# The compressed branch of an attention: one matrix of values for two heads, high and low parts of the probabilities in one operand

## The edit

The transposed compressed probabilities of one group fill 64 partitions, 4 heads by 16 positions. Before, the 128 partitions held two groups at full precision, and each head had an f32 matmul with a matrix of its own. Now the 128 partitions hold one group twice: its high part on partitions 0 to 63, written by ScalarE, and its low part on 64 to 127, written by VectorE. The values stand as matrices of 128 columns, 64 for each head of a pair, in a high and a low part, and repeated on both halves of the partitions. Two rounded matmuls with such matrices, high and low, give both heads of the pair; they are put behind the other matmuls of `values`. For it the compressed values are now computed once for 64 rows, in the bank of the compressed keys, split in high and low there, and replicated over the partitions by four matmuls with 0/1 rows. VectorE masks the result in four instructions for the four groups.

```diff
-        vcx = sb("vcx", [P, 2, 8, DH])
+        vw = sb("vw", [P, 2, GROUPS, 4, DH], F32R)
...
-        hidk_hi, hidk_lo = cmpr[:, 0:128], cmpr[:, 128:256]
-        hidv_hi, hidv_lo = cmpr[:, 256:768], cmpr[:, 768:1280]
+        hid_hl = [cmpr[:, 0:256], cmpr[:, 256:512]]
+        v_hl = cmpr[0:64, 512:640]
+        rep_rows = cmpr[0:64, 640:1152]
+        cp_hl = cmpr[:, 0:1024].rearrange("p (v e s) -> p v e s", v=2, e=2)
...
 # ScalarE
                 if i == HEAD0 + 2:
                     u = USE["pcT"]
                     sc.wait_ge(pcT_done, 1)
-                    sc.activation(pcT[:, :, :].rearrange("p a s -> p (a s)"), acc(u)[:, :], ACT.Copy).then_inc(acc_free[u % 4], 1)
+                    for e in range(2):
+                        sc.activation(cp_hl[0:64, :, e, :], acc(u)[64 * e:64 * e + 64, :].rearrange("p (v s) -> p v s", v=2),
+                                      ACT.Copy).then_inc(cp_hi, 1)
...
                 if i == W1 + 2:
-                    sc.activation(hidk_hi, misc(m)[:, 0:128], ACT.Copy).then_inc(hid_hi, 1)
-                    sc.activation(hidv_hi.rearrange("p (c j n) -> p c j n", c=8, j=4),
-                                  misc(m)[:, 128:256].rearrange("p (c n) -> p c n", c=8).unsqueeze(2)
-                                  .broadcast_to([P, 8, 4, 16]), ACT.Copy).then_inc(hid_hi, 1)
+                    sc.activation(hid_hl[0], misc(m)[:, 0:256], ACT.Copy).then_inc(hid_hi, 1)
+                    sc.activation(rep_rows.rearrange("p (g j n) -> p g j n", g=GROUPS, j=8),
+                                  ident[0:64, 0:64].rearrange("p (g n) -> p g n", g=GROUPS).unsqueeze(2)
+                                  .broadcast_to([64, GROUPS, 8, 16]), ACT.Copy).then_inc(rep_ready, 1)
                 if i == W1 + 3:
                     sc.wait_ge(misc_done, misc_count(MISC["kcn"]))
+                    sc.activation(v_hl[:, 0:64], misc(MISC["kcn"])[0:64, 64:128], ACT.Copy).then_inc(v_hi, 1)
...
 # VectorE
+                if h == 2:
+                    u = USE["pcT"]
+                    for e in range(2):
+                        ve.wait_ge(cp_hi, e + 1)
+                        ins = ve.scalar_tensor_tensor(out=cp_hl[64:128, :, e, :],
+                                                      in0=acc(u)[64 * e:64 * e + 64, :].rearrange("p (v s) -> p v s", v=2),
+                                                      scalar=1.0, in1=f(cp_hl[0:64, :, e, :]), op0=ALU.mult, op1=ALU.subtract)
+                    ins.then_inc(acc_free[u % 4], 1)
...
                 if i == FIRST["vv"] + 1:
                     m = MISC["vrep"]
+                    link(ve.tensor_tensor(bd[:, 0:4], bd[:, 0:4], bd[:, 4:8], ALU.add))
                     ve.wait_ge(misc_done, misc_count(m))
-                    for hf in range(2):
-                        ins = ve.tensor_tensor(vcx[:, hf, :, :], misc(m)[:, hf * DH:(hf + 1) * DH].unsqueeze(1).broadcast_to([P, 8, DH]),
-                                               bd[:, :].unsqueeze(2).broadcast_to([P, 8, DH]), ALU.mult)
+                    ghd = misc(m)[:, :].rearrange("p (g x d) -> p g x d", g=GROUPS, x=2)
+                    for g in range(GROUPS):
+                        ins = ve.tensor_tensor(vw[:, :, g, :, :], ghd[:, g, :, :].unsqueeze(2).broadcast_to([P, 2, 4, DH]),
+                                               bd[:, 0:4].unsqueeze(1).unsqueeze(3).broadcast_to([P, 2, 4, DH]), ALU.mult)
                     ins.then_inc(misc_free[m % 4], 1)
...
                 if i == FIRST["qb"] + 2:
                     sums(NORM_Q1, 5)
                     ve.wait_ge(squares, 8)
+                    ve.tensor_tensor(v_hl[:, 64:128], misc(MISC["kcn"])[0:64, 64:128], f(v_hl[:, 0:64]), ALU.subtract).then_inc(v_lo, 1)
...
                 if i == W1 + 2:
-                    ve.wait_ge(hid_hi, 2)
-                    ve.tensor_tensor(hidk_lo, misc(m)[:, 0:128], f(hidk_hi), ALU.subtract)
-                    ve.tensor_tensor(hidv_lo.rearrange("p (c j n) -> p c j n", c=8, j=4),
-                                     misc(m)[:, 128:256].rearrange("p (c n) -> p c n", c=8).unsqueeze(2)
-                                     .broadcast_to([P, 8, 4, 16]),
-                                     f(hidv_hi).rearrange("p (c j n) -> p c j n", c=8, j=4),
-                                     ALU.subtract).then_inc(misc_free[m % 4], 1)
+                    ve.wait_ge(hid_hi, 1)
+                    ve.tensor_tensor(hid_hl[1], misc(m)[:, 0:256], f(hid_hl[0]), ALU.subtract).then_inc(misc_free[m % 4], 1)
...
 # TensorE, values(pair)
-                if pair == 0:
-                    u = USE["pcT"]
-                    wait_misc_read(pe, MISC["vrep"])
-                    pe.wait_ge(acc_free[u % 4], u // 4 + 1)
                 for b in range(2):
                     for e in range(2):
                         pe.matmul(o[e], v_sb[:, 0, b * S + g * DH:b * S + (g + 1) * DH], pTa[e][:, b * S:(b + 1) * S],
-                                  start=b == 0, stop=False)
-                for e in range(2):
-                    h = 2 * pair + e
-                    pe.matmul(o[e], vcx[:, h // 8, h % 8, :], pcT[:, h // 8, :], start=False, stop=True)
+                                  start=b == 0, stop=b == 1)
                 for b in range(2):
                     for e in range(2):
-                        ins = pe.matmul(o[e][:, P:S], v_sb[:, 1, b * S + g * DH:b * S + (g + 1) * DH], pTb[e][:, b * P:(b + 1) * P],
-                                        start=False, stop=True, skip_group_check=True)
+                        pe.matmul(o[e][:, P:S], v_sb[:, 1, b * S + g * DH:b * S + (g + 1) * DH], pTb[e][:, b * P:(b + 1) * P],
+                                  start=False, stop=True, skip_group_check=True)
+                if pair == 0:
+                    u = USE["pcT"]
+                    wait_misc_read(pe, MISC["vrep"])
+                    pe.wait_ge(acc_free[u % 4], u // 4 + 1)
+                for x in range(2):
+                    w = vw[:, x, g, 2 * (pair % 2):2 * (pair % 2) + 2, :].rearrange("p j d -> p (j d)")
+                    ins = pe.matmul(o_bank, w, cp_hl[:, g // 2, g % 2, :], start=False, stop=x == 1, skip_group_check=True)
                 ins.then_inc(o_done, 1)
...
 # TensorE, the compressed keys and values
                 if i == W1 + 2:
...
+                    for c in range(2):
+                        w = slice(W2V - W2K + 64 * c, W2V - W2K + 64 * c + 64)
+                        l = slice(128 + 64 * c, 128 + 64 * c + 64)
+                        ins = three(misc(m)[0:64, 64:128], hid_hl[0][:, l], hid_hl[1][:, l], sw_hi[:, w], sw_lo[:, w], c == 0, c == 1)
                     ins.then_inc(misc_done, 1)
...
                 if i == W1 + 3:
                     m = MISC["vrep"]
                     wait_misc_free(pe, m)
-                    for hf in range(2):
-                        for c in range(2):
-                            w = slice(W2V + 64 * c, W2V + 64 * c + 64)
-                            l = slice(256 * c + P * hf, 256 * c + P * (hf + 1))
-                            ins = three(misc(m)[:, DH * hf:DH * (hf + 1)], hidv_hi[:, l], hidv_lo[:, l], sw_hi[:, w], sw_lo[:, w],
-                                        c == 0, c == 1)
+                    pe.wait_ge(v_lo, 1)
+                    pe.wait_ge(rep_ready, 1)
+                    for g in range(GROUPS):
+                        ins = pe.matmul(misc(m)[:, g * P:(g + 1) * P], rep_rows[:, g * P:(g + 1) * P], v_hl, start=True, stop=True)
                     ins.then_inc(misc_done, 1)
```

More of the change, by code:

```diff
@@ L111, in hybrid_layer @@
         pbuf = sb("pbuf", [P, 768 + 2 * 768])
-        vcx = sb("vcx", [P, 2, 8, DH])
+        with nc.sbuf_tensor("asq2", [P, 1024], F32) as asq2:
+            pass
+        vw = sb("vw", [P, 2, GROUPS, 4, DH], F32R)
         pcT = sb("pcT", [P, 2, S])
@@ L115, in hybrid_layer @@
         cmpr = sb("cmpr", [P, 1280 + 128], F32R)
-        sw_hi = sb("sw_hi", [P, NSMALL], F32R)
-        sw_lo = sb("sw_lo", [P, NSMALL], F32R)
+        sw_hi = sb("sw_hi", [P, NSMALL - W2K], F32R)
+        sw_lo = sb("sw_lo", [P, NSMALL - W2K], F32R)
         prm = sb("prm", [P, NPRM])
@@ L152, in hybrid_layer @@
         Dr = xs[:, :, :].rearrange("p t (m s) -> p (t m) s", s=S)
-        asq = [(vcx[:, :, :, :].rearrange("p a b d -> p (a b d)").rearrange("p (m s) -> p m s", s=S), 0, 4),
+        asq = [(asq2[:, :].rearrange("p (m s) -> p m s", s=S), 0, 4),
                (pcT[:, :, :], 4, 6), (asq3[:, :].rearrange("p (m s) -> p m s", s=S), 6, 8)]
@@ L225, in hybrid_layer @@
         sq_summed = sem("sq_summed")
-        hid_hi = sem("hid_hi")
+        hid_hi, rep_ready, v_hi, v_lo = sem("hid_hi"), sem("rep_ready"), sem("v_hi"), sem("v_lo")
+        cp_hi = sem("cp_hi")
         c_copied = sem("c_copied")
@@ L404, in _ @@
             sc.activation(ng_hl[:, :, 0:48], smraw[:, 0:384].rearrange("p (k n) -> p k n", k=KC), ACT.Copy)
-            sc.activation(sw_hi[:, 384:], smraw[:, 384:], ACT.Copy).then_inc(small_hi, 1)
```

(34 more changed lines are left out.)

## The computation

```python
def compress(kv, pos, w1, w2):
    ...
    return jax.nn.gelu(blk @ w1) @ w2

vc = compress(kvs(z_vc), cmp_pos_v[l], cmp_v_w1[l], cmp_v_w2[l])
...
s_c = jnp.einsum('bqgjd,bcgd->bqgjc', qb, kc) * scale
p_c = masked_softmax(s_c, mask_c)
o_c = jnp.einsum('bqgjc,bcgd->bqgjd', p_c.astype(vc.dtype), vc)
...
o = gb[:, :, 0] * o_c + gb[:, :, 1] * o_s + gb[:, :, 2] * o_w
```

## Baseline

| | |
|---|---|
| time, median of 3 runs | 483.09 us (482.84 to 483.18) |
| profiled execution, span | 481.4 us |
| TensorE matmuls busy (PE) | 475.2 us, 99% |
| VectorE busy (DVE) | 354.7 us, 74% |
| ScalarE busy (ACT) | 280.3 us, 58% |
| TensorE on the chain that ended last | 98% |
| granted TensorE clock | 1.000 |

### One profiled run, no edit

How to read it: one execution, slowest core, us unless ns; L and a number is a source line. 1 busy time by engine, 2 the same in 40 slices (tenths; PEclk the granted TensorE clock), 3 DMA queues, 4 the chain that set the end, 5 groups by cost and what they waited for, 6 DMA issues and landing times.

```text
span 481.4 us, 7336 instructions
## 1 busy us (share of the span) xinstructions
PE 475.2 (99%) x2795; PEld 410.0 (85%) x2795; DVE 354.7 (74%) x630; ACT 280.3 (58%) x451; POOL 16.3 (3%) x27
## 2 busy tenths in 40 slices
PE   7999999999999999999999999999999999999997
PEld 7998998788999777877788888888888888888886
DVE  3999899699897886766754758777777777764332
ACT  4755886775777897566753435755555555453320
POOL 2000210220000000000000000000000000000000
PEclk9999999999999999999999999999999999999999
DMA  8755979724243346243434452655555455555402
GB/s 309 264 170 195 372 290 257 274 88 175 88 144 120 135 159 231 91 174 95 167 116 147 150 205 83 247 197 199 208 199 176 176 181 191 207 208 175 174 1 87
DMA packets 12993, 85.78 MB, mean 178 GB/s; under 512 B 1568, under 2 KB 1824, under 8 KB 3104
## 3 DMA queue, kind: packets, MB, share of 16 engines
q1 hardware_dynamic: 12096, 82.32, 47.5%
q0 software_dynamic: 432, 2.10, 1.5%
q10 hardware_dynamic: 432, 0.91, 0.5%
HBM read 83.22 MB, written 1.05 MB: 175 GB/s over the span
## 4 chain that ended last, share of the span: by engine, by line
PE 98%; DVE 0%; POOL 0%; issue 0%; ACT 0%; POOLq 0%; DVEq 0%
PE bank L1121 19%; PE bank L1122 19%; PE bank L1123 19%; PE bank L1159 16%; PE bank L1162 8%; PE bank L1295 3%; PE bank L1242 2%; PE bank L1331 2%; PE bank L1535 1%; PE bank L1304 1%; PE bank L1252 1%; PE bank L1379 1%; PE bank L1314 1%; PE bank L1338 1%; PE bank L1335 1%; PE bank L1279 0%
## 5 line engine op out<-in xcount | busy, mean ns | idle before, releaser
L680 DVE TENSOR_TENSOR w_lo<-raw,w_hi 128x2048 fp32r<-128x2048 f32 x71 | 162.5, 2290 | 49.9 <-ACT w_hi L375 49.6
L375 ACT ACTIVATE w_hi<-raw 128x2048 fp32r<-128x2048 f32 x72 | 138.0, 1917 | 48.0 <-PE bank L1123 41.4
L1159 PE MATMUL bank<-h_hl,w_hi 128*128 128x512 f32 x336 | 80.3, 391 | 0.0
L1159 PEld LDWEIGHTS bank<-h_hl,w_hi 128*128 128x128 f32 x336 | 61.7, 188 | 11.9
L1121 PE MATMUL bank<-w_hi,h_hl 128*128 128x512 f32 x160 | 63.6, 398 | 0.0
L1123 PE MATMUL bank<-w_hi,h_hl 128*128 128x512 f32 x160 | 62.5, 390 | 0.0
L1122 PE MATMUL bank<-w_lo,h_hl 128*128 128x512 f32 x160 | 62.4, 390 | 0.0
L1121 PE MATMUL bank<-w_hi,act 128*128 128x512 f32 x150 | 59.1, 394 | 0.0
L1123 PE MATMUL bank<-w_hi,act 128*128 128x512 f32 x150 | 58.5, 390 | 0.0
L1122 PE MATMUL bank<-w_lo,act 128*128 128x512 f32 x150 | 58.4, 390 | 0.0
L1162 PEld LDWEIGHTS bank<-h_hl,w_lo 128*128 128x128 f32 x336 | 43.1, 191 | 1.6
(11 more groups left out here) (245 smaller groups left out, 740.2 us busy)
## 6 DMA issues: line engine op xcount, KB each, us to landing
raw<-stream_dram SPq DMA_DIRECT2D x72, 1024.0 KB, 4.8
w<-stream_dram SPq DMA_DIRECT2D x4, 1024.0 KB, 9.2
raw<-stream_dram SPq DMA_DIRECT2D x2, 512.0 KB, 7.5
act<-act POOLq DMA_DIRECT2D x2, 512.0 KB, 13.0
xs<-x_dram POOLq DMA_DIRECT2D x1, 1024.0 KB, 5.2
out_dram<-xs SPq DMA_DIRECT2D x3, 256.0 KB, 2.0
xs<-x_dram ACTq DMA_DIRECT2D x1, 512.0 KB, 5.0
xs<-x_dram SPq DMA_DIRECT2D x1, 512.0 KB, 4.8
```

The lines of the kernel that those rows point to most:

```text
L375: sc.activation(w_hi[:, i % HL, :], raw[:, i % RAW, :], ACT.Copy).then_inc(hi_ready, 1)
L680: ve.tensor_tensor(w_lo[:, i % HL, :], raw[:, i % RAW, :], f(w_hi[:, i % HL, :]), ALU.subtract).then_inc(lo_ready, 1)
L1159: ins = pe.matmul(acc(u + mt)[:, :], w_hi[:, s, c:c + P], a_hl[:, k, :, :].rearrange("p x s -> p (x s)"), start=n == 0, stop=n == 2 * KC - ...
```

## Timing with the edit

Change in run time: +0.33%.

The changed kernel takes 484.32 us (484.15 to 486.05, 11 executions), the kernel before 483.09 us (482.84 to 483.54, 11 executions): ratio 1.0033, 95% interval 1.0025 to 1.0041. It is slower; between the medians by 1.23 us, or 0.25%. The forecast was 483.7 us within 482.5 to 484.9.

The account below looks back on a forecast made before the run. The prediction took TensorE, busy 475.2 of 481.4 us, to bound the kernel. Its terms, -1.6 - 0.45 + 1.2 + 1.5 = +0.65 us, gave 483.7 us, 8 times in 10 between 482.5 and 484.9.

Parts of the forecast that it names:

- The compressed values of eight pairs: In each pair's values matmuls, two rounded matmuls (about 0.22 us) replace four passes (0.43 us): -1.6 us over eight pairs.
- The replication and its preparation: On TensorE, six small matmuls and four of 128 columns, about 0.8 us, replace twelve taking 1.26 us: -0.45 us.
- VectorE's four spreadings: At head 0's second scores, TensorE ready at 116.7 us waits for a bank released at about 117.9: +1.2 us.
- The low parts come 1.5 us after TensorE asks: Compressed probabilities' low parts, from VectorE, are ready at 144.6 us; TensorE wants them at 143.15: one wait, +1.5 us.
- Sum +0.65 us: Whole kernel: two savings on TensorE and two added waits, -1.6 - 0.45 + 1.2 + 1.5 us, sum to +0.65 us.
- The strongest way to the other side: VectorE and ScalarE have unseen slack, both TensorE waits vanish and only the removed work counts: 481.1 us.

## Afterwards

### Why the prediction was right, and which terms were off

The main cause of the measured outcome: the change saves TensorE, the engine that sets the end, about 1.8 us by the traces, and makes it wait twice for VectorE, by 1.9 us for the low parts of the compressed probabilities and by 0.95 us for the bank that the spreading of the values reads. With the low parts taken earlier in VectorE's order the changed kernel took 482.40 us, with the spreading taken earlier 483.50 us, with both 481.49 us, against 484.32 us for the change as it was made and 483.1 us for the kernel before. That is shown: each move changes no instruction, only VectorE's order, and takes away one of the waits.

Point by point:

- *The compressed values of eight pairs save 1.6 us, 0.2 a pair.* Nearly right: 1.47 us. At the last pair 2.22 us became 2.02. At the third pair nothing is saved at the end: TensorE then waits at the next panel for a bank that ScalarE empties, so that it is 2.71 us before and 2.72 with both blocks moved. The forecast took the four instructions of a pair of heads for four passes, one after another. Their sum of 0.43 us is right, and it is all that the price needs, but they start two at a time, and each two take 0.22 us, where a rounded matmul of as many columns takes 0.12. So a plain f32 matmul is two instructions, each about two rounded passes long, and two instructions of 64 columns ran at a time. The Trainium skill (FP8 and Floating Point Precision, TensorE Precision Notes) counts four passes for true FP32; with the starts read like this the trace agrees, and "two passes" for a plain matmul holds only as a count of its instructions.
- *The replication and its preparation save 0.45 us.* 0.33 us. The four replicating matmuls held TensorE for 0.59 us instead of 1.26, and the six added small ones took 0.35; a pause of 0.1 us ahead of the replication came, and one of 0.1 us ahead of the small ones went.
- *VectorE's four spreadings make TensorE wait 1.2 us at head 0's second scores.* The mechanism was right, the size somewhat high: TensorE lost 0.95 us. TensorE was there at about 116.8 us, by the pace of these scores where nothing stops them (116.7 forecast); the release came at 117.6 and not 117.9, since VectorE began 0.46 us earlier than before, where 0.3 was reckoned, and took 2.67 us with the tiny sum instead of 2.75.
- *The low parts come 1.5 us after TensorE asks.* The mechanism was right, and this term was the most mis-sized: it was 1.9 us. The two low parts took 1.39 us as reckoned. Too small was the 0.5 us given to ScalarE's second copy. Half the partitions did not make a copy shorter: the first of two copies of 64 partitions by 512 elements was followed by the next other instruction after 1.23 us, where one copy of 128 by 512 had been followed after 0.49, so the exponentials came 0.74 us later. The Trainium skill (VectorE: DVE Perf Modes, the section on the TRN2 errata) gives a ScalarE instruction a fixed part and a part by elements in the free dimension, with no term for partitions; the trace agrees, with 1.21 us for the two and 0.60 us for the one. Another 0.15 us passed between the end of the low parts and TensorE's start, for which the forecast had nothing.
- *Sum +0.65 us.* By the traces at full clock -1.47 - 0.33 + 0.95 + 1.9 = +1.05 us, and +1.23 us between the medians. The terms missed by 0.1, 0.1 and 0.4 us to one side and by 0.25 to the other, so a part of the miss cancelled, which is luck. The remaining 0.2 us was not followed; its cause stays open.
- *What the sum left out.* 3 of 11 executions had a mean granted clock of 0.996. In the one that was profiled TensorE ran at the lower of its two levels (1.2 GHz instead of 2.4) for 3.4 us behind the 1.9 us wait. Twenty-one matmul starts of 0.12 us took 3.99 us there, 1.5 us more than at full clock. That fits the three executions at 485.53 to 486.05 us; the other eight, at 484.15 to 484.52 us, are slower than the kernel before without it.
- *The strongest way to the other side, both waits vanishing, with 481.1 us.* Not what happened, but with both taken away by order alone the kernel was at 481.49 us.

### What to carry to other kernels

When TensorE is the limit, price a change by what it removes there and by when the other engines hand over what it now needs: follow the new operand back through the programs of its producers, and count what stands ahead of it in each. VectorE ran its instructions in the order written here: it stood idle for 1.02 us although the input of the low parts, a few instructions further on, was there. Look for idle time of the producer ahead of the new work: most of the low parts' 1.39 us fitted into the 1.02 us in which VectorE stood for ScalarE, and moving two blocks, with no instruction changed, turned +1.2 us into -1.6 us. A copy on half the partitions was not half a copy: cut in two by partitions it held ScalarE for 1.23 us instead of 0.49.

### What the runs showed of the hardware

A single wait of TensorE of 1.9 us, after 26 us of work or more without one, was followed in 4 of 21 executions (3 of 11, and 1 of 10 with only the spreading moved) by a mean granted clock of 0.996. The profile of one of the 11 shows where: the clock goes to its lower level about 1.4 us after work had started again, near 146.9 us, for 3.4 us; in the other three the place was not seen. In the profiled execution of the kernel with only the spreading moved the same wait left the clock at 1.00. In the 16 executions of the two kernels without that wait, and in 21 of the kernel before beside them, none was below 0.999, though the kernel with only the low parts moved kept the wait of 0.7 us. What decides whether the clock falls was not tried.

The instructions of plain f32 matmuls of 64 columns started two at a time, within 0.01 us, and each two took 0.22 us at 256 moving columns; rounded matmuls of 128 columns and 256 moving columns started one by one, 0.12 us apart. Which two go together the trace does not show.
